# Projections and attention as one program on each engine, without a common end between them

### What is the reference?

```python
xn = rmsnorm(x, norm_w)
qa, ka, va, za, qb, kb, vb, zb, gates = split(xn @ w_in)
# A: 8 heads x 64, over all earlier keys
z = qa @ ka.T * dh**-0.5
log_1m = where(visible, log_sigmoid(-z), 0.0)
later = reversed_cumsum(log_1m) - log_1m
oa = where(visible, exp(log_sigmoid(z) + later), 0.0) @ va
# B: 8 query heads on 2 key heads, window 128, sinks, relative bias
ob = softmax_with_sink(rms(qb) @ rms(kb).T * dh**-0.5 + bias) @ vb
y = [oa * silu(za), ob * silu(zb)] @ w_branch      # one product for each branch
out = x + (sum over branches of sigmoid(gates) * y) @ w_out
```

### Which lines change?

The block of `phase_in` is gone. Its five programs are kept, and those of `phase_sb` are appended to them, one combined program for each engine in one block. Between the two halves each engine has waits of its own: PE waits for all of ScalarE's evacuations and for the last output of branch B (PSUM is read out); ScalarE waits until PE has finished all groups and the stores of keys, values and branch B's outputs have landed; VectorE and GpSimd wait for the stores of the features and of branch B's outputs. SyncE's program already ended with waits for all stores. The two-element tile `warm` is allocated last, after `f_xt`, so that it lies elsewhere.

```diff
-        with nc.Block() as block:
-            block.sync(sync_prog)
...
+        def pe_clear(e):
+
+            e.wait_ge(ev_act, tally["a"])
+            e.wait_ge(ob_rdy, 16)
+
+        def act_clear(e):
+
+
+            e.wait_ge(grp_rdy, len(evno))
+            e.wait_ge(ob_rdy, 16)
+            for i in range(4):
+                e.wait_ge(st_k[i], 16 * NC)
+                e.wait_ge(st_v[i], 16 * (NC if i == 3 else NC - 1))
+            for i in range(2):
+                e.wait_ge(st_ob[i], 16 * 8)
+
+        def stored(e):
+
+            for i in range(4):
+                e.wait_ge(st_fo[i], 16 * NF)
+            for i in range(2):
+                e.wait_ge(st_ob[i], 16 * 8)
...
-        warm = sb("b_warm", [128, 2], F32)
...
         xt = sb("f_xt", [128, 4, 512], F32)
+        warm = sb("b_warm", [128, 2], F32)
...
+        def sync_both(e):
+            T.in_sync(e)
+            sync_prog(e)
+
+        def pool_both(e):
+            T.in_pool(e)
+            T.stored(e)
+            pool_prog(e)
+
+        def pe_both(e):
+            T.in_pe(e)
+            T.pe_clear(e)
+            pe_prog(e)
+
+        def dve_both(e):
+            T.in_dve(e)
+            T.stored(e)
+            dve_prog(e)
+
+        def act_both(e):
+            T.in_act(e)
+            T.act_clear(e)
+            act_prog(e)
...
         with nc.Block() as block:
-            block.sync(sync_prog)
...
+            block.sync(sync_both)
+            block.gpsimd(pool_both)
+            block.tensor(pe_both)
+            block.vector(dve_both)
+            block.scalar(act_both)
```

More of the change, by code:

```diff
@@ L699, in act_prog @@
                         inverse(11 + f)
-        with nc.Block() as block:
-            block.sync(sync_prog)
[L703 to L706, removed]
+        def pe_clear(e):
[14 more added lines that the diff above has]
+                e.wait_ge(st_ob[i], 16 * 8)
+        T.in_sync, T.in_pool, T.in_pe, T.in_dve, T.in_act = sync_prog, pool_prog, pe_prog, dve_prog, act_prog
+        T.pe_clear, T.act_clear, T.stored = pe_clear, act_clear, stored
 def phase_sb(nc, T):
@@ L1404, in act_prog @@
                                      in_=cols(second_pass_banks(s)[:, x * 1024:(x + 1) * 1024], 2, half), func=AF.Exp).then_inc(w_rdy, 1)
-        with nc.Block() as block:
-            block.sync(sync_prog)
[L1408 to L1411, removed]
+        def sync_both(e):
[17 more added lines that the diff above has]
+            act_prog(e)
+        with nc.Block() as block:
+            block.sync(sync_both)
[3 more added lines that the diff above has]
+            block.scalar(act_both)
 def _t5_buckets(rel):
```

### Where does the old version spend its time?

One profiled execution on the slowest core, in us unless ns is written; L12 is line 12 of the kernel. 1 busy time (PEld: TensorE's weight loads), 2 busy tenths in 40 slices (PEclk: granted clock), 3 DMA queues, 4 the chain that ended last, 5 costly groups with the idle time before them and its releaser, 6 DMA issues.

```text
span 1826.1 us, 38799 instructions; the slowest of 8 cores (1806.9 to 1826.1 us)
## 1 busy us (share of the span) xinstructions
PE 1685.5 (92%) x14192; PEld 741.4 (41%) x14192; DVE 529.8 (29%) x790; ACT 1398.9 (77%) x1681; POOL 403.0 (22%) x557
## 2 busy tenths in 40 slices
PE   3899999999999789999999999999999999999996
PEld 1344444443444334334334344343333344444445
DVE  2356665654000010223214132133023131222212
ACT  2455656544333589999999999999999999999991
POOL 2223232223443120012112021021002031112232
PEclk9899999999999779999999999999999999999999
DMA  9745555324653283365568375576425475667794
GB/s 190 214 139 162 151 162 153 104 80 93 118 109 94 83 172 122 111 164 101 159 163 171 107 172 125 150 187 140 129 92 134 113 172 150 134 150 151 155 197 90
DMA packets 264629, 253.89 MB, mean 139 GB/s; under 512 B 132896, under 2 KB 223136, under 8 KB 264320
## 3 DMA queue, kind: packets, MB, share of 16 engines
q0 software_dynamic: 138800, 94.14, 28.7%
q1 hardware_dynamic: 124928, 156.98, 28.6%
q10 hardware_dynamic: 720, 0.29, 0.1%
HBM read 241.13 MB, written 42.21 MB: 155 GB/s over the span
## 4 chain that ended last, share of the span: by engine, by line
PE 29%; ACT 25%; issue 11%; DMA 0%; DVE 0%; ACTq 0%; POOLq 0%; DVEq 0%; SPq 0%
ACT b_LW L1403 18%; PE b_Z L1066 10%; PE b_Z L1140 6%; ACT b_LW L1396 6%; PE b_Z L1100 4%; PE b_Z L1151 3%; PE b_Z L1160 3%; PE b_Z L1109 1%; PE b_Z L1071 1%; DMA b_V<-v_d 0%; PE b_Z L1120 0%; ACT L1398 0%; ACT L1389 0%; DVE b_base L1335 0%; ACT b_warm L1389 0%
## 5 line engine op out<-in xcount | busy, mean ns | idle before, releaser
L1396 ACT ACTIVATE b_LW<-b_Z 128x1024 bf16<-128x1024 f32 (+1 forms) x592 | 543.0, 984 | 36.5 <-PE b_Z L1066 18.0
L1403 ACT ACTIVATE b_LW<-b_Z 128x1024 bf16<-128x1024 f32 (+1 forms) x592 | 522.2, 979 | 15.5 <-PE b_Z L1109 14.6
L1066 PE MATMUL b_Z<-b_QT,b_KT 64*128 64x256 bf16 (+1 forms) x4736 | 416.3, 273 | 72.4 <-ACT b_LW L1396 32.6
L1066 PEld LDWEIGHTS b_Z<-b_QT,b_KT 64*128 64x128 bf16 x4736 | 161.0, 95 | 362.6 <-issue 353.2
L1109 PE MATMUL b_Z<-b_LW,b_cb 128*128 128x512 bf16 (+1 forms) x1184 | 294.3, 371 | 0.0
L1326 DVE CAST b_CS<-b_Z 128x512 bf16<-128x512 f32 (+1 forms) x127 | 79.2, 624 | 458.2 <-PE b_Z L1100 458.2
L83 PE MATMUL ps<-xwo,wt 128*128 128x512 bf16 x896 | 197.9, 381 | 4.7 <-ACT fo L693 3.9
L1002 POOL TENSOR_TENSOR f_mg<-f_m 128x512 bf16<-128x512 f32 (+1 forms) x40 | 41.9, 1048 | 599.6 <-DVE f_m L1293 598.7
L1140 PE MATMUL b_Z<-b_LW,b_V 128*64 128x256 bf16 (+1 forms) x2368 | 161.4, 280 | 7.4 <-DMA b_V<-v_d 5.6
L1109 PEld LDWEIGHTS b_Z<-b_LW,b_cb 128*128 128x128 bf16 x1184 | 92.1, 98 | 126.9 <-issue 59.9
L1328 DVE TENSOR_TENSOR b_CS<-b_Z,b_base 128x512 bf16<-128x512 f32 x152 | 104.9, 690 | 130.5 <-PE b_Z L1100 130.5
(11 more groups left out here) (103 smaller groups left out, 1436.2 us busy)
## 6 DMA issues: line engine op xcount, KB each, us to landing
b_KT<-kt_d SPq DMA_DIRECT2D x138, 512.0 KB, 4.3
b_V<-v_d SPq DMA_DIRECT2D x69, 512.0 KB, 4.9
xs<-hT SPq DMA_DIRECT2D x15, 2048.0 KB, 10.8
f_wr<-w_br POOLq DMA_DIRECT2D x37, 256.0 KB, 6.9
v_d<-vo POOLq DMA_DIRECT2D x65, 128.0 KB, 2.6
kt_d<-kto POOLq DMA_DIRECT2D x64, 128.0 KB, 2.0
g_d<-fo POOLq DMA_DIRECT2D x64, 128.0 KB, 2.1
f_wr<-w_out POOLq DMA_DIRECT2D x32, 256.0 KB, 6.2
```

The costliest lines, as they stand in the source:

```text
L1066: ins = e.matmul(z[:, c0 + lo:c0 + 256], lhsT=KT[rh * 64:(rh + 1) * 64, sl, pp * 512 + j * 128:pp * 512 + (j + 1) * 128], rhs=QT[rh * 64:( ...
L1396: e.activation(out=cols(LW[:, s % RS, x * 1024:(x + 1) * 1024], 2, half), in_=cols(first_pass_bank(x), 2, half), func=AF.Softplus).then_in ...
L1403: e.activation(out=cols(LW[:, s % RS, x * 1024:(x + 1) * 1024], 2, half), in_=cols(second_pass_banks(s)[:, x * 1024:(x + 1) * 1024], 2, ha ...
```

### What were the times without the change?

| | |
|---|---|
| median of 3 runs | 1830.52 us (1828.38 to 1869.7) |
| the profiled execution | 1827.65 us, span of its slowest core 1826.1 us |
| spans of the 8 cores | 1806.9 to 1826.1 us |
| PE busy | 1685.5 us (92%) |
| ACT busy | 1398.9 us (77%) |
| DVE, POOL busy | 529.8 us (29%), 403.0 us (22%) |
| projections, to the end of the last evacuation | about 612.6 us |
| store of a feature tile (`g_d<-fo`) | 2.1 us from issue to landing |

### Faster or slower?

The kernel now needs 0.5% less time.

| | before | after |
|---|---|---|
| median of 19 runs | 1828.38 us (1823.78 to 1939.44) | 1819.23 us (1814.07 to 1964.7) |
| ratio after / before | | 0.995 (95% interval 0.9935 to 0.9966) |
| spans of the 8 cores, profiled execution | 1806.9 to 1826.1 us | 1801.2 to 1818.7 us |
| PE busy, slowest core | 1685.5 us | 1678.2 us |
| ACT busy, slowest core | 1398.9 us | 1397.7 us |

The kernel became faster by 0.5%: 1828.38 x 0.005 = 9.1 us, and by the interval between 6.2 and 11.9 us. The ratio leaves out executions in which one die was disturbed, which the ranges include.

The account below looks back on a forecast made before the run. PE was taken as the limit up to the boundary, ScalarE just behind it, with nothing computing between. From 1829 us, 1829 - 6.9 = 1822; predicted 1822.5 us, 1817 to 1828 in 8 of 10 cases.

Parts of the forecast that it names:

- the sum: Whole kernel: 1829 us, the level of the undisturbed runs, less 6.9 us saved at the phase boundary, giving 1822 us.
- the idle time at the boundary of the two phases: Between last evacuation (612.64) and first softplus (620.96) nothing computes; PE idles 7.96 us, ScalarE 6.92 us, put to the common end.
- The size of the saved pause: At the phase boundary, the first softplus comes at about 614.1 in place of 620.96, saving 6.9 us.
- The step that made it good: Behind the boundary, PE waits only for the last evacuation; ScalarE's 1.28 us table load starts there too, at about 612.7.
- the landing of the last store and the wait for all engines: At the phase boundary, these waits go; the saving was given as 6.9 us, with no split between them.
- The clock: In the 20 us behind the boundary, at 0.50; a shorter pause may give at most 1 us more, ScalarE being 89% busy.
- The prediction's strongest rival: Shifted attention phase costs the slowest core 9.6 us through the clock, giving 1832 us; no chance of its own given.

### Why was the prediction right?

The time came within the range: 1819.2 us, where 1822.5 us was forecast, with 1817 to 1828 us as the range. The gain of 9.1 us (6.2 to 11.9 us by the interval) was put at 6.5 us, so the mechanism and its size were right and the forecast was low by 2.6 us. The time was 3.3 us under the forecast: 0.6 us of it because the kernel before took 1828.4 us in place of the 1829 of the sum, 0.4 us because the forecast stood above its own sum (1829 - 6.9 = 1822.1), some 0.6 us by the clock, which the sum left out, and 1.7 us by what stays open below. The range of 1817 to 1828 us was wide enough to hold almost no gain too, so a time inside it by itself says little; the traces carry the mechanism.

**The main cause is the idle time at the boundary of the two phases.** Before, the first softplus of the attention began 8.32 us after the end of the last evacuation of the projections, and TensorE idled for 7.96 us; after, this pause is 1.53 us and the idle time 1.26 us, and each of the eight cores shows the pause within 0.02 us. With a pause of 8.16 us put back into the changed kernel and everything else of the change kept, it took 1829.8 us against 1829.7 us of the kernel before, a ratio of 1.0001 (0.9988 to 1.0014): no gain was left to see.

**The size of the saved pause** was forecast as 6.9 us and measured as 6.8 us. The step that made it good was to ask what the first instruction behind the boundary needs. PE needs PSUM read out, that is the last evacuation; ScalarE needs its own table load. The prediction let both begin at once: the load came 0.13 us after the evacuation and PE's first score 0.56 us after it, still in time for the softplus. From the start of that load to the first softplus it was 1.40 us before (620.96 - 619.56) and 1.40 us after (616.68 - 615.28). What stood between the evacuation and the load, 6.92 us, could go, and went down to 0.13 us. The Trainium skill's page "ScalarE: Activation LUTs", section "What ACT_TABLE_LOAD costs", gives about 1283 ns for a load and some 1380 ns of drain with it, about 2.66 us for a switch. The 1.28 us of the load agree with the trace; the 1.40 us from its start to the first softplus leave no room for such a drain behind it, nor do the 0.13 us ahead of it, and the measurement decides.

**What the pause was made of** the prediction did not split: it named the landing of the last store and the wait for all engines together. With PE and ScalarE also waiting for the stores, in the single program, the pause was 4.22 us and the kernel took 1825.9 us, a ratio of 0.9981 (0.9957 to 1.0004). So the end of one block and the start of the next cost 8.32 - 4.22 = 4.1 us, and waiting for stores that the first scores and softplus do not need cost 4.22 - 1.54 = 2.7 us.

**The clock** was put at 1 us more at most, since ScalarE limits the stretch behind the boundary. It gave 0.6 us that can be shown: the first pass, from the first softplus to the table load of the first exp, took 15.31 us in place of 15.87, in the median of the cores. Once PE had idled for 7.96 us it began at a granted clock of 0.50, the 1.2 GHz level; after 1.26 us of idling it began at the full 2.4 GHz (four matmuls of the first score in 0.29 us in place of 0.40), and in the kernel after, core 1 had 0.88 over 4 us and then 0.50. A pause of the same 8.1 us in which PE made 30 matmuls gave a first pass of 15.27 us, against 15.90 us with PE idle. The Trainium skill's page "TensorE: Matmul & The Clock Gate", Part 1, says that "the default state is throttled, and activity releases the throttle"; the two runs with the pause put back agree, with nearly the same pause ending at 0.50 or at 0.93 by what PE did in it. Why the clock then fell to 0.50 within the first pass, with PE busy for 3.61 us of 4, is not shown.

**Where the way to a slower kernel went.** The prediction's strongest rival was that the shifted phase would cost the slowest core 9.6 us through the clock. It did not: the granted clock of the slowest core was 0.970 before and 0.977 after, and the spans of the cores moved down together, from 1806.9 to 1826.1 us before to 1801.2 to 1818.7 us after.

**What stays open.** The pause (6.8 us) and the first pass (0.6 us) make 7.4 us, and the middle of the measurement is 9.1 us. The 1.7 us between them lie within its interval. In one profile of each, the time from the last evacuation to the end fell by about 8 us in the median of the cores (1210.0 to 1201.8), which scatters by some 10 us from core to core. No run isolates this remainder. Nor is a small saving elsewhere excluded: with the pause put back, the interval leaves room for 2.2 us (0.12% of 1829.7), and with only the tile allocated elsewhere, which gave a ratio of 1.0002 (0.9987 to 1.0017), for 2.4 us. Neither shows a gain of its own. That a part of the remainder is the clock later in the attention is not shown either: between the pause with PE idle and the one with PE busy, the mean span of the eight cores differs by 1.2 us, give or take 1.4.

### What carries over to other kernels?

For a common end between two phases, read the distance from the last computing instruction to the first one behind it, then subtract what the first one needs in any case (here the last evacuation and a table load, 1.5 us of 8.3 us); the difference, here 6.8 us, is what the forecast of the gain should rest on, and here it was the same on every core. The common end of two blocks can cost more than the waits it stands for: here 4.1 us over the landing of the last stores, and those only have to be awaited by whoever overwrites or reads that memory. A fixed pause of 7 us is 0.4% of a kernel of 1828 us, so it shows in the time only over many runs, but in a single trace at once.

### What did the runs show of the hardware?

PE's clock in the first attention steps fell to 0.50 soon after a warm start too: on core 1 of the changed kernel it was 0.88 for about the first 4 us behind the first softplus and 0.50 in the next 4 us, although PE was busy for 3.61 us of these. Six of its eight cores read 0.50 in the second 4 us; cores 0 and 2 had 0.62 and 0.64 there and 0.81 and 0.79 in the third. A cold start did not always stay cold either: in the kernel before, cores 0 and 6 rose to 0.88 and 1.00 in the third 4 us, the other six stayed at 0.50. So the start that was kept warm was repaid in the first few us, here with 0.6 us, and what the clock did later differed from core to core.

The length of an idle time did not settle the clock behind it by itself. With PE and ScalarE also waiting for the stores, PE idled for 3.89 to 3.92 us on every core, and its first scores were at half clock on five cores (0.40 us for four matmuls) and at full clock on three (0.29 us). After 1.26 us of idling all eight had 0.29 us, after 7.8 us and more all had 0.40 us.

Six ScalarE copies of 128x980, each waiting for the one before through a semaphore, took 6.57 us together:

```profile
L731 ACT ACTIVATE sq<-sq x6: 1019/1019/1020, 607.2 to 612.7; 128x980 bf16<-128x980 bf16 x6
```

One copy takes 1.02 us (the three numbers are the shortest, median and longest in ns), so the five gaps between them are (6.57 - 6 x 1.02) / 5 = 0.09 us each: a chain on one engine through a semaphore cost about a tenth of a microsecond for each link.
